# Two-layer hybrid decoder trunk on eight cores: attention tiles of both heads' queries of one class, and low parts of the query weights on VectorE

## The chip, the cores and the metric

The kernel runs on the eight cores of one Trainium2 chip. Every core computes 128 of the 1024 output positions and exchanges nothing with the others. The metric is the device time of the slowest core in microseconds (us); a lower one is better.

## The reference, cut to what matters

The model width is 1024, there are 16 heads of 64 numbers, and 1024 positions, all in float32. Layer 0 is a convolution module (a gated product, a causal depthwise convolution of width 31 over 2048 channels, a LayerNorm over channels, a SiLU gate `z`, an output projection). Behind it one shared pair of keys and values is made. Layer 1 is the attention that the change is about:

```python
proj = u @ w_in                                   # (S, 4 * 1024): three query groups and a gate
for g, (window, dil) in enumerate(((128, 1), (512, 4), (2048, 16))):
    q = rope_partial(rmsnorm(q_all[:, :, g], q_g[g]), pos)
    o, lse = dilated_attention(q, k_sh, v_sh, window // dil, dil)
    outs.append(o); lses.append(lse)
wts = softmax(stack(lses), axis=0)
o = einsum('gbsh,gbshd->bshd', wts, stack(outs))
return (o * silu(gate)) @ w_out
```

A query at position t sees, in group g, the keys at distances 0, dil, ..., window. Merging the groups by their denominators is the same as one softmax over all scores of the three groups together, and so the kernel does it: the exponentials of the groups are added where they meet on a key, and divided by one sum.

## The kernel before, in words

**Stages.** Each core keeps 704 key positions (`NK`; 512 of its own parity and 192 of the other) and its 128 queries. It runs the gated product and the convolution channel block by channel block (16 blocks of 128 channels), with the blocks of z between and behind them, then the LayerNorm and the output projection, the embedding gate, the value projection (six token tiles `TOKENS` of up to 128 positions), the keys, and the heads (16 heads, two to a pair). A short output stage ends it.

**Weights.** A float32 weight block of 128 x 1024 is brought in by a DMA of SyncE (`W_raw`, three buffers), rounded by ScalarE to a high part (`W_hi`, line 958, four buffers), and GpSimd subtracts the two for a low part (`W_lo`, line 485). TensorE multiplies high by high, high by low and low by high. `w_split` counts the low parts in the order of the blocks; SyncE waits for it before it fills a buffer again, and ScalarE waits for the block four places back to be used.

**The convolution's end.** VectorE makes 23 of the 31 taps in PSUM (line 1516). The other eight are made on ScalarE (`side_products`, line 1048) and added up by GpSimd (`add_products`, line 518), in three stages of 2, 3 and 2 products (`STAGES`) behind the first. ScalarE also takes each z out of PSUM (`z_out`, line 1071), and TensorE's next block but one of z waits for that. GpSimd sums channels and squares (`add_channel`, lines 526 and 530). Two products with a matrix of ones make the mean and the mean square out of them.

**The heads.** The order is written out by hand on each engine. For a pair of heads, TensorE projects the pair's queries and gates two pairs ahead (`project`, four weight blocks, two of them per head, 12 instructions of 512 columns per head, line 801). VectorE and ScalarE make the gate, the rotation and the norm of the queries (`query`), TensorE turns them (`turn_queries`, line 827) and ScalarE copies them out (`query_copy`). For each head s:
- `scores(s)` (line 838): three products of the head's 64 rows of queries by 384, 384 and 512 key columns, 1280 in all;
- `maxima(s)` (line 1673): VectorE takes each group out of PSUM with a mask and the query's norm, and keeps the lowest;
- `exps(s)` (line 1301): one exponential over 1280 columns on ScalarE, with the sum;
- `add_groups(s)` (lines 1682 to 1687): two additions of groups and a reciprocal of the sum;
- `turn_probs(s)` (line 850): six transposes, copied out by ScalarE (`copy_turned`, line 1308);
- for a pair, `gate_scale` (line 1697): the gates by the reciprocals, two products of 64 columns on VectorE, turned by `turn_gates` and copied by `gate_copy`; then `weigh_values` (line 860), six products with 256 columns; `output` (line 1706) multiplies by the gates.
In between, VectorE rotates the last two key blocks one step at a time (`KEY_STEPS`: heads 0 to 9, one step each, lines 1729 to 1741), and ScalarE makes the high parts of two blocks per head (`query_weights_hi(s + 1)`, right behind `exps(s)`), whose low parts GpSimd makes. TensorE's order in an odd head is scores, turned queries of the next pair, values of the pair before, turned probabilities of the head before, projection; in an even head it is scores, turned probabilities, turned gates, projection. In the last four heads pieces of the output projection (`EARLY_OUT`) stand in place of the query projection.

## Time and profile before

| what | us |
|---|---|
| median of 3 runs | 1031.86 |
| the runs, lowest to highest | 1029.88 to 1036.92 |
| the profiled execution's own time | 1030.07 |
| its span on the slowest core, from the first to the last instruction | 1028.3 |
| spans of the eight cores | 1022.8 to 1028.3 |

The rows further down come from the slowest core of this one execution. A time at a row's start counts from the start of the span, and the number behind it is a duration. "x6" at the end of a row says that it merges six instructions. What stands in square brackets is the idle time of the engine ahead of the row and what ended it. PE is TensorE, PEld its weight loads, DVE VectorE, ACT ScalarE, POOL GpSimd, SP SyncE. A matmul's end is modelled, so a row's duration can reach a little over the start of the next.

### The profile page before, as it was taken

What the parts mean: (1) busy time and instruction counts of PE and PEld (TensorE: products, weight loads), DVE (VectorE), ACT (ScalarE), POOL (GpSimd) and SP (SyncE); (2) the same over time, 40 slices, a digit from 0 to 9 for tenths busy, and PEclk for the clock granted to TensorE, in tenths of its full rate; (3) what the DMA queues carried; (4) which work ended last, traced back from release to release, by engine and by line L of the source; (5) the groups of instructions that cost most, each with busy time, mean ns of one, the idle gap of its engine ahead of it and who ended that gap; (6) DMA issues with size and microseconds to landing.
All of it is one profiled execution on the core that took longest, in us unless ns stands there. A gap on an engine that the chain in (4) does not pass through costs nothing.

```text
span 1028.3 us, 12770 instructions; the slowest of 8 cores (1022.8 to 1028.3 us)
## 1 busy us (share of the span) xinstructions
PE 995.4 (97%) x4918; PEld 846.5 (82%) x4918; DVE 736.6 (72%) x881; ACT 468.7 (46%) x622; POOL 615.9 (60%) x345
## 2 busy tenths in 40 slices
PE   7999999999999999899899999999999999899998
PEld 6787888788788788899899999899778997566553
DVE  6986999999999999996994102867310587888631
ACT  7466555455556455435650002423212447666432
POOL 1058888888888888866875544545442365657100
PEclk8999999999999999999999999999999999999999
DMA  8312112112121121256782222122221224444461
GB/s 269 95 37 81 44 56 80 42 55 62 42 69 49 41 76 41 81 153 185 202 242 83 63 78 66 41 82 63 62 62 41 83 83 140 126 123 131 152 205 45
DMA packets 29004, 95.90 MB, mean 93 GB/s; under 512 B 3472, under 2 KB 3984, under 8 KB 28944
## 3 DMA queue, kind: packets, MB, share of 16 engines
q1 hardware_dynamic: 22752, 79.43, 25.9%
q10 hardware_dynamic: 6192, 15.67, 5.0%
q8 instruction: 39, 0.64, 0.3%
q14 instruction: 21, 0.17, 0.1%
HBM read 88.79 MB, written 6.29 MB: 92 GB/s over the span
## 4 chain that ended last, share of the span: by engine, by line
PE 46%; DVE 30%; POOL 11%; issue 8%; ACT 4%; DMA 1%; ACTq 0%; DVEq 0%; SPq 0%; POOLq 0%
PE psum L608 27%; DVE psum L1516 19%; PE psum L765 6%; POOL part L518 6%; POOL W_lo L485 3%; PE psum L878 3%; PE psum L801 2%; PE psum L860 2%; PE psum L838 2%; PE psum L629 1%; ACT W_hi L958 1%; DVE YR L1553 1%; DVE Y L1549 1%; DVE Y L1520 1%; DVE UK L1412 1%
## 5 line engine op out<-in xcount | busy, mean ns | idle before, releaser
L485 POOL TENSOR_TENSOR W_lo<-W_raw,W_hi 128x1024 fp32r<-128x1024 f32 x117 | 299.7, 2568 | 160.5 <-ACT W_hi L958 157.9
L608 PE MATMUL psum<-U,W_hi 128*128 128x512 f32 (+1 forms) x1536 | 382.1, 371 | 12.9 <-ACT TMP L1071 4.3
L1516 DVE SCALAR_TENSOR_TENSOR psum<-glu,vecs,psum 128x720 f32<-128x720 f32 x351 | 341.4, 973 | 19.6 <-issue 7.5
L608 PEld LDWEIGHTS psum<-U,W_hi 128*128 128x128 f32 x1536 | 279.8, 190 | 57.8 <-ACT TMP L1071 4.6
L518 POOL TENSOR_TENSOR part<-part,prod 128x720 f32<-128x720 f32 x112 | 195.8, 1748 | 61.5 <-ACT prod L1048 50.6
L608 PE MATMUL psum<-U,W_lo 128*128 128x512 f32 (+1 forms) x768 | 221.3, 370 | 0.0
L608 PEld LDWEIGHTS psum<-U,W_lo 128*128 128x128 f32 x768 | 142.1, 190 | 20.3
L608 PE MATMUL psum<-UK,W_hi 128*128 128x352 f32 x512 | 115.7, 328 | 7.7 <-DVE YR L1553 2.4
L1048 ACT ACTIVATE prod<-glu,vecs 128x720 f32<-128x720 f32 x112 | 97.5, 891 | 49.3 <-POOL part L518 49.3
L958 ACT ACTIVATE W_hi<-W_raw 128x1024 fp32r<-128x1024 f32 x91 | 94.2, 1048 | 8.1 <-DMA W_raw<-in_w 8.0
L608 PEld LDWEIGHTS psum<-UK,W_hi 128*128 128x128 f32 x512 | 88.3, 191 | 9.8 <-DVE YR L1553 3.2
L608 PE MATMUL psum<-UK,W_lo 128*128 128x352 f32 x384 | 93.5, 325 | 0.0
L494 POOL TENSOR_TENSOR zero<-zero 128x1 f32<-128x1 f32 x31 | 7.9, 256 | 119.5 <-PE psum L608 70.2
L608 PEld LDWEIGHTS psum<-UK,W_lo 128*128 128x128 f32 x384 | 67.6, 190 | 0.0
L1056 ACT ACTIVATE psum<-part 128x720 f32<-128x720 f32 x15 | 11.6, 776 | 114.7 <-DVE Y L1520 79.0
L608 PE MATMUL psum<-YR,W_hi 128*128 128x352 f32 x256 | 62.0, 323 | 0.0
L1582 DVE TENSOR_TENSOR H<-H,psum 128x704 f32<-128x704 f32 x8 | 7.0, 887 | 74.8 <-PE psum L608 74.6
L1623 DVE TENSOR_TENSOR k_square<-k_square,SIG 128x704 f32<-128x704 f32 x8 | 7.1, 892 | 55.1 <-ACT k_square L1324 55.1
L608 PEld LDWEIGHTS psum<-YR,W_hi 128*128 128x128 f32 x256 | 44.6, 189 | 0.0
L838 PE MATMUL psum<-keys,qT 64*128 64x384 f32 (+1 forms) x96 | 38.6, 535 | 0.0
L765 PE MATMUL psum<-W_hi,V_hi 128*128 128x512 f32 (+1 forms) x96 | 37.8, 394 | 0.0
L765 PE MATMUL psum<-W_hi,V_lo 128*128 128x512 f32 (+1 forms) x96 | 37.4, 390 | 0.0
(196 smaller groups left out, 1409.3 us busy)
## 6 DMA issues: line engine op xcount, KB each, us to landing
W_raw<-in_w SPq DMA_DIRECT2D x122, 512.0 KB, 3.7
W<-in_w SPq DMA_DIRECT2D x18, 512.0 KB, 5.8
z_dram<-TMP ACTq DMA_DIRECT2D x16, 352.0 KB, 3.7
XF<-in_xT SPq DMA_DIRECT2D x7, 512.0 KB, 12.0
H<-z_dram ACTq DMA_DIRECT2D x8, 352.0 KB, 8.0
H<-in_xkT ACTq DMA_DIRECT2D x8, 352.0 KB, 8.2
cos<-z_dram ACTq DMA_DIRECT2D x4, 352.0 KB, 4.4
sin<-z_dram ACTq DMA_DIRECT2D x4, 352.0 KB, 6.3
```

The source lines that it names most:

```text
L485: pool.tensor_tensor(W_lo[:, n % PARTS, :], W_raw[:, n % RAWS, :], W_hi[:, n % PARTS, :].bitcast(F32), ALU.subtract).then_inc(w_split, 1)
L518: pool.tensor_tensor(part[:, c % 2, :], part[:, c % 2, :], prod[:, g % 2, :], ALU.add).then_inc(part_add, 1)
L608: last = pe.matmul(acc[:, to:to + n_cols], w[:, n % PARTS, cols], xs, start=start and j == 0, stop=stop and j == 2)
L765: last = pe.matmul(bank(V_BANKS[t])[0:tn, :], x[:, k, t0:t0 + tn], w[:, n % PARTS, cols], start=k == 0 and j == 0, stop=k == KT - 1 and j ...
L801: last = pe.matmul(QP[pair % 2], x[:, k, :], w[:, n % PARTS, cols], start=k == 0 and i == 0, stop=k == KT - 1 and i == 2)
L838: pe.matmul(SC[g], qT[rows, pair % 2, g, :], ks, start=True, stop=True, skip_group_check=True).then_inc(sc_ready, 1)
L860: last = pe.matmul(PVO, v_tile(t)[0:tn, pair * P:(pair + 1) * P], probT[0:tn, :, t * P:(t + 1) * P], start=t == 0, stop=t == TILES - 1, sk ...
L878: last = pe.matmul(accs[h], x, W1[:, n % SLOTS1, h * BANK:(h + 1) * BANK], start=start, stop=stop, skip_group_check=True)
L958: act.activation(W_hi[:, n % PARTS, :], W_raw[:, n % RAWS, :], ACT.Copy).then_inc(w_hi_act, 1)
L1048: act.activation(prod[:, g % 2, :], tap(c % 2, k), ACT.Copy, scale=vec(V_CW + c * TAPS + k)).then_inc(prod_ready, 1)
L1056: act.activation(CONV, part[:, c % 2, :], ACT.Copy).then_inc(conv_seed, 1)
L1516: dve.scalar_tensor_tensor(out=CONV, in0=src, scalar=vec(V_CW + c * TAPS + j), in1=CONV, op0=ALU.mult, op1=ALU.add).then_inc(conv_step, 1)
```

## The change

**Tiles.** A score tile now holds 128 queries of another kind: the 64 queries of one class (every second position) of both heads of a pair, instead of the 128 queries of one head. The two groups with a step reach only the keys of the queries' own class, so a tile takes 384 + 192 + 256 = 832 columns. To keep the heads apart, `qT` holds two blocks with zeros in the other head's rows, and a product runs over all 128 rows. The masks are kept for each class (`masks`, and `masks_b` for the far keys of the second class, loaded ahead of the value projection). The token tiles of values are those of the classes: the first two take every second position.

**Behind the scores.** The norm of the queries is applied before they are turned (`query_scale`, a product of 384 columns on VectorE). `add_groups` adds half as many columns, copies 32, and makes a diagonal matrix of the reciprocals (`diag`, 128 columns). `turn_probs` multiplies five blocks by that diagonal, as plain products, in place of six transposes. `gate_scale` is gone; the gates are turned as they are.

**Low parts.** In heads 0 to 10 VectorE makes the low part of the second of the head's two blocks (`query_low`, behind `output` and ahead of `rotate`), GpSimd that of the first; each waits for the other's count. ScalarE has another order in even heads: the root of the next pair's norms and the copies stand ahead of the high parts.

**The convolution's last channel.** ScalarE's `z_out` of the second z of the trail stands ahead of the last five side products, and GpSimd adds the products of stage two ahead of the channel sums.

```diff
+DVE_QUERY = [AT_KQ["q", (s + 1) // 2 + 2, (s + 1) % 2 * 2 + 1] for s in range(HEADS - 5)]
...
+                if n == AT_KQ["q", 1, 3]:
+                    pool.wait_ge(gemm_done, AT_KQ["k", PAIRS - 1] + 1)
+                    pool.memset(qT[:, :, :, :, :].rearrange("p b c g n -> p (b c g n)"), 0.0).then_inc(qt_zero, 1)
+                    pool.memset(prob[:, :, 0:OPEN], 0.0).then_inc(qt_zero, 1)
+                if n in DVE_QUERY:
+                    continue
+                if n - 1 in DVE_QUERY:
+
+                    pool.wait_ge(w_split, n)
...
-                                last = pe.matmul(bank(V_BANKS[t])[0:tn, :], x[:, k, t0:t0 + tn], w[:, n % PARTS, cols],
+                                last = pe.matmul(bank(V_BANKS[t])[0:tn, :], tokens(x[:, k, :], t), w[:, n % PARTS, cols],
...
-                pe.wait_ge(q_ready, 2 * (pair + 1))
+                pe.wait_ge(q_scaled, pair + 1)
...
-                for g, ks in enumerate((k_rows[:, FAR:NK], k_rows[:, MID:OWN], k_rows[:, 0:OWN])):
+                for g, cols in enumerate((slice(FAR, NK), slice(MID + c, OWN, CLASSES), slice(c, OWN, CLASSES))):
...
-                    pe.matmul(SC[g], qT[rows, pair % 2, g, :], ks, start=True, stop=True,
+                    pe.matmul(SC[g], qT[:, pair % 2, c, g, :], keys[:, pair, cols], start=True, stop=True,
...
-                    last = pe.transpose(PT[0:tn, t * P:(t + 1) * P], prob[:, s % 2, src:src + tn], ident[:, :])
+
+                pe.wait_ge(diag_set, s + 1)
+                pr, by = prob[:, s % 2, :], diag[:, s % 2, :]
+                near = OPEN + G2C
+                for block, (at0, n) in enumerate([(near + j * P, P) for j in range(NEAR_TILES)] + [(OPEN, P), (0, OPEN)]):
+                    last = pe.matmul(PT[0:n, block * P:(block + 1) * P], pr[:, at0:at0 + n], by, start=True, stop=True,
+                                     skip_group_check=True)
...
-                if c < CT - 1:
-                    side_products(c, *STAGES[1])
+                if c == CT - 1:
+                    z_out(Z_LAST[1], z_bank(1))
+                side_products(c, *STAGES[1])
...
+                    query_log(0)
+                    query_exp(0)
...
-                query_weights_hi(s + 1)
-                if s:
-                    copy_turned(s - 1)
-                if hh == 0 and pair >= 1:
-                    gate_copy(pair - 1)
-
                 if hh == 0 and pair + 1 < PAIRS:
                     query_log(pair + 1)
                     query_exp(pair + 1)
+                if hh:
+                    query_weights_hi(s + 1)
+                if s:
+                    copy_turned(s - 1)
+                if hh == 0:
+                    if pair >= 1:
+                        gate_copy(pair - 1)
+                    query_weights_hi(s + 1)
...
+            def query_scale(pair):
+
+                dve.wait_ge(q_root, pair + 1)
+                dve.wait_ge(q_ready, 2 * (pair + 1))
+                dve.tensor_tensor(by_head(qtok), by_head(qtok), r6[:, pair % 3, :].unsqueeze(2).broadcast_to(
+                    [P, 2 * GROUPS, HEAD]), ALU.mult).then_inc(q_scaled, 1)
...
+                dve.tensor_scalar(diag[:, s % 2, :], ident[:, :], linv[:, s % 2:s % 2 + 1], None,
+                                  ALU.mult).then_inc(diag_set, 1)
+
+            def query_low(n):
+                dve.wait_ge(w_hi_act, ACT_HI.index(n) + 1)
+                dve.wait_ge(w_split, n)
+                dve.tensor_tensor(W_lo[:, n % PARTS, :], W_raw[:, n % RAWS, :], W_hi[:, n % PARTS, :].bitcast(F32),
+                                  ALU.subtract).then_inc(w_split, 1)
...
+            query_scale(0)
...
-                if s % 2:
-                    gate_scale(s // 2)
-                    if s >= 3:
-                        output(s // 2 - 1)
+                if s % 2 == 0 and s // 2 + 1 < PAIRS:
+                    query_scale(s // 2 + 1)
+                if s % 2 and s >= 3:
+                    output(s // 2 - 1)
+                if s < len(DVE_QUERY):
+                    query_low(DVE_QUERY[s])
```

What the change moves on the engines stands below as lists of instructions in their order, with the line of the kernel, the tiles and the semaphores waited for; no time is in them. First VectorE in an odd head (head 3), from its last masked pass to the next head's first, before:

```order
L1673 ISA small 128x1
L1682 TENSOR_TENSOR prob<-prob 128x384 [waits p_exp]
L1685 RECIPROCAL linv<-small 128x1 [waits gl_ready]
L1687 TENSOR_TENSOR prob<-prob 128x192 [waits p_step]
L1697 TENSOR_SCALAR gl<-sg,linv 128x64 [waits l_step,gate_ready]
L1697 TENSOR_SCALAR gl<-sg,linv 128x64
L1706 TENSOR_TENSOR oT<-psum,glT 64x128 [waits gt_copied,o_ready]
L1706 TENSOR_TENSOR oT<-psum,glT 64x128
L1738 TENSOR_TENSOR shuf<-shuf,sin 128x704 [waits k_step]
L1673 ISA prob,small<-psum,masks,r_77 128x384 [waits pt_ready,sc_ready,p_exp,q_root]
```

The same stretch in the changed kernel:

```order
L1736 ISA small 128x1
L1744 TENSOR_TENSOR prob<-prob 128x192 [waits p_exp]
L1746 RECIPROCAL linv<-small 128x1
L1750 COPY prob<-prob 128x32 [waits p_step]
L1752 TENSOR_TENSOR prob<-prob 128x96
L1754 TENSOR_SCALAR diag<-ident,linv 128x128 [waits l_step]
L1769 TENSOR_TENSOR oT<-psum,glT 64x2x64 [waits gt_copied,o_ready]
L1769 TENSOR_TENSOR oT<-psum,glT 64x2x64
L1760 TENSOR_TENSOR W_lo<-W_raw,W_hi 128x1024 [waits w_split,w_hi_act]
L1802 TENSOR_TENSOR shuf<-shuf,sin 128x704 [waits k_step]
L1736 ISA prob,small<-psum,masks,eps_d 128x384 [waits sc_ready,pt_ready,p_exp]
```

The two products `gl` are gone, `diag` has come in, and `W_lo`, with waits for GpSimd's count and ScalarE's high part, stands between `output` and the next head's first masked pass.

ScalarE in an even head, from the exponentials to the next pair's copied queries, before:

```order
L1301 ACTIVATE prob,small<-prob,small 128x1280 [waits l_step,sc_masked]
L958 ACTIVATE W_hi<-W_raw 128x1024 [waits gemm_done,w_in2]
L958 ACTIVATE W_hi<-W_raw 128x1024 [waits gemm_done,w_in0]
L1308 ACTIVATE probT<-psum 128x768 [waits pt_ready]
L1314 ACTIVATE glT<-psum 128x128 [waits gt_ready]
L1282 ACTIVATE r_77<-r_77,eps_d 128x6 [waits q_sum]
L1288 ACTIVATE r_77<-r_77 128x6 [waits q_log]
L1292 ACTIVATE qT<-psum 128x384 [waits qt_ready]
```

The same stretch in the changed kernel:

```order
L1351 ACTIVATE prob,small<-prob,small 128x832 [waits l_step,sc_masked]
L1327 ACTIVATE r_77<-r_77,eps_d 128x6 [waits q_sum]
L1333 ACTIVATE r_77<-r_77 128x6 [waits q_log]
L1358 ACTIVATE probT<-psum 128x640 [waits pt_ready]
L1364 ACTIVATE glT<-psum 128x128 [waits gt_ready]
L1002 ACTIVATE W_hi<-W_raw 128x1024 [waits gemm_done,w_in2]
L1002 ACTIVATE W_hi<-W_raw 128x1024 [waits gemm_done,w_in0]
L1341 ACTIVATE qT<-psum 64x6x64 [waits qt_ready]
L1341 ACTIVATE qT<-psum 64x6x64
```

The two high parts moved from the place right behind the exponentials to the end of the head, and the copy of the queries became two.

ScalarE at the convolution's last channel, before (`part` is that channel's first product, `TMP` a z that is taken out of PSUM):

```order
L1040 ACTIVATE part<-glu,vecs 128x720 [waits glu_halo,conv_seed]
L1048 ACTIVATE prod<-glu,vecs 128x720 [waits part_add] x2
L1062 ACTIVATE R<-Y 128x704 [waits sq_add,y_ready]
L1048 ACTIVATE prod<-glu,vecs 128x720 [waits part_add] x3
L1071 ACTIVATE TMP<-psum 128x704 [waits z_stored,gemm_done]
L958 ACTIVATE W_hi<-W_raw 128x1024 [waits gemm_done,w_in0]
L1074 DMA z_dram<-TMP 128x704 [waits z_ready]
L1048 ACTIVATE prod<-glu,vecs 128x720 [waits part_add] x2
```

The same in the changed kernel:

```order
L1084 ACTIVATE part<-glu,vecs 128x720 [waits glu_halo,conv_seed]
L1092 ACTIVATE prod<-glu,vecs 128x720 [waits part_add] x2
L1106 ACTIVATE R<-Y 128x704 [waits sq_add,y_ready]
L1115 ACTIVATE TMP<-psum 128x704 [waits z_stored,gemm_done]
L1002 ACTIVATE W_hi<-W_raw 128x1024 [waits gemm_done,w_in0]
L1118 DMA z_dram<-TMP 128x704 [waits z_ready]
L1092 ACTIVATE prod<-glu,vecs 128x720 [waits part_add] x5
```

The second z of the trail is taken out ahead of five products instead of between three and two of them.

## Rows read from the trace of the kernel before

**Rows 1.** Busy time by stretches: us, then each engine's busy time, TensorE's granted clock.
```profile
core 3: us, PE busy (x) PEld busy (x) DVE busy (x) ACT busy (x) POOL busy (x), PEclk, DMA share, GB/s
867.86:968.23 100.37, 94.93 (x375) 62.20 (x374) 81.86 (x178) 61.33 (x106) 57.10 (x24) 0.95 0.42 131
431.60:435.93 4.33, 0.00 (x2) 0.00 (x1) 4.15 (x6) 1.59 (x3) 4.19 (x3) 0.84 0.40 121
435.93:441.37 5.44, 5.44 (x18) 5.44 (x19) 5.26 (x6) 3.51 (x5) 5.30 (x4) 0.50 0.19 72
```

**Rows 2.** Timeline of TensorE, heads 4 to 7: start, duration, instruction.
```profile
900.42 2.41 PE L838 MATMUL psum<-keys,qT 64*128 64x384 f32 x6
902.77 0.87 PE L850 MATMUL psum<-ident,prob 128*128 128x128 f32 x6
...
909.20 2.32 PE L860 MATMUL psum<-probT,v_many 128*128 128x256 f32 x10
...
915.68 2.41 PE L838 MATMUL psum<-keys,qT 64*128 64x384 f32 x6
...
925.69 4.08 PE L860 MATMUL psum<-probT,v_many 128*128 128x256 f32 x10 [1.07 <-ACT probT L1308]
```

**Rows 3.** Timeline of VectorE and ScalarE around head 5.
```profile
906.59 0.89 DVE L1741 TENSOR_TENSOR keys<-keys,shuf 128x704 f32<-128x704 f32 x1
...
907.45 0.78 ACT L1308 ACTIVATE probT<-psum 128x768 f32<-128x768 f32 x1
907.56 0.62 DVE L1673 CUSTOM_DVE_ANT_0 prob<-psum,masks,r 128x384 f32<-128x384 f32 x1
...
908.30 0.29 ACT L1282 ACTIVATE r<-r,eps_d 128x6 f32<-128x6 f32 x1
...
908.62 0.21 ACT L1288 ACTIVATE r<-r 128x6 f32<-128x6 f32 x1
...
910.02 1.36 ACT L1301 ACTIVATE prob<-prob,small 128x1280 f32<-128x1280 f32 x1
...
911.38 1.04 ACT L958 ACTIVATE W_hi<-W_raw 128x1024 fp32r<-128x1024 f32 x1
```

**Rows 4.** Timeline of GpSimd and VectorE where both work.
```profile
896.24 4.71 POOL L485 TENSOR_TENSOR W_lo<-W_raw,W_hi 128x1024 fp32r<-128x1024 f32 x2 [1.04 <-ACT W_hi L958]
...
899.23 2.48 DVE L1738 TENSOR_TENSOR shuf<-shuf,sin 128x704 f32<-128x704 f32 x1
...
912.73 4.72 DVE L1697 TENSOR_SCALAR gl<-sg,linv 128x64 f32<-128x64 f32 x2
```

**Rows 5.** Groups by shape in the heads: count, busy us, mean ns, idle before.
```profile
L1673 DVE CUSTOM_DVE_ANT_0 prob<-psum,masks,small 128x512 f32<-128x512 f32 x16 | 13.0, 810 | 2.3
L1673 DVE CUSTOM_DVE_ANT_0 prob<-psum,masks,small 128x384 f32<-128x384 f32 x16 | 10.8, 677 | 2.3
```

**Rows 6.** VectorE's low parts at the program's start: least, median, most ns.
```profile
L1443 DVE TENSOR_TENSOR W_lo<-W_raw,W_hi x5: 1161/1221/1225, 8.8 to 60.0; 128x1024 fp32r<-128x1024 f32 x5
```

**Rows 7.** Timelines of ScalarE, GpSimd and VectorE ahead of the first head.
```profile
862.72 3.14 ACT L958 ACTIVATE W_hi<-W_raw 128x1024 fp32r<-128x1024 f32 x3
...
863.86 7.03 POOL L485 TENSOR_TENSOR W_lo<-W_raw,W_hi 128x1024 fp32r<-128x1024 f32 x3 [2.88 <-ACT W_hi L958]
...
868.93 0.62 DVE L1673 CUSTOM_DVE_ANT_0 prob<-psum,masks,r 128x384 f32<-128x384 f32 x1 [3.52 <-PE psum L838]
```

**Rows 8.** Timelines at the convolution's end: ScalarE, GpSimd, TensorE.
```profile
469.72 0.76 ACT L1071 ACTIVATE TMP<-psum 128x704 f32<-128x704 f32 x1 [0.79 <-PE psum L608]
...
469.85 1.71 POOL L530 TENSOR_TENSOR sum_sq<-sum_sq,R 128x704 f32<-128x704 f32 x1
...
475.55 1.35 PE L629 MATMUL psum<-sum_sq,ones_c 128*128 128x352 f32 x4
```

**Rows 9.** A piece of the chain of waits in the value projection.
```profile
743.33 40.95 PE psum L765 x180
```

**Rows 10.** Weight loads in the costliest groups of the page.
```profile
L608 PEld LDWEIGHTS psum<-U,W_hi 128*128 128x128 f32 x1536 | 279.8, 190 | 57.8 <-ACT TMP L1071 4.6
```

More of the change, by code:

```diff
@@ L57 @@
 G2W = OWN
-MASKS = NEAR + G1W + G2W
-TOKENS = [(t, min(P, NK - t)) for t in range(0, NK, P)]
+CLASSES = 2
+G1C, G2C, FARC = G1W // CLASSES, G2W // CLASSES, FAR // CLASSES
+ROWC = P // CLASSES
+MASKS = NEAR + G1C + G2C
+MASKS_A = CLASSES * NEAR + G1C + G2C
+REST = FARC - P
+OPEN = CLASSES * REST
+NEAR_TILES = NEAR // P
+TOKENS = ([(slice(c, CLASSES * P, CLASSES), P) for c in range(CLASSES)] +
+          [(slice(FAR + j * P, FAR + (j + 1) * P), P) for j in range(NEAR_TILES)] + [(slice(CLASSES * P, FAR), CLASSES * REST)])
 TILES = len(TOKENS)
+BLOCKS_P = NEAR_TILES + 2
 SIDE = 8
@@ L1859 @@
         qcs = np.concatenate([np.cos(qa), np.cos(qa), -np.sin(qa), np.sin(qa)], axis=1)
-        masks = []
-        for (window, step), reach in zip(WINDOWS, (keys[FAR:], keys[MID:OWN], keys[:OWN])):
-            dist = queries[:, None] - reach[None, :]
-            seen = (dist >= 0) & (dist <= window) & (dist % step == 0) & (reach >= 0)[None, :]
-            masks.append(np.where(seen, f(0), f(1e30)))
+        near, far = [], []
+        for c in range(CLASSES):
+            rows = np.tile(queries[c::CLASSES], 2)
+            for (window, step), reach, to in zip(WINDOWS, (keys[FAR:], keys[MID + c:OWN:CLASSES], keys[c:OWN:CLASSES]),
+                                                 (near, far, far)):
+                dist = rows[:, None] - reach[None, :]
+                seen = (dist >= 0) & (dist <= window) & (dist % step == 0) & (reach >= 0)[None, :]
+                to.append(np.where(seen, f(0), f(1e30)))
+        masks = near + far
         arrays = {
```

147 lines of the change are left out of this document (79 added, 68 removed).

## The prediction

> **What bounds the kernel now.** I read four views, in this order: the busy time by stretches, TensorE's timeline in the head stage, one head on VectorE, ScalarE and GpSimd, and the costs by shape. The stretches come first [rows 1]: between the first scores and those of head 12 TensorE is busy 94.93 of 100.37 us and VectorE 81.86, so the stage leans on TensorE. The timeline says how [rows 2]. An undisturbed pair of heads takes 15.26 us (900.42 to 915.68), and nothing in it is idle; the mean pair takes 100.37/6 = 16.73. The surplus comes from pairs in which TensorE waits for a copy that was late because VectorE was: at 925.69 it had waited 1.07 us for `probT`, and ten instructions then took 4.08 instead of 2.32. VectorE is late because two 64-column products `gl` took 4.72 us, and a product of two SBUF tiles 2.48 instead of 0.89 [rows 3], while GpSimd was making low parts [rows 4]. So three things share the bound: TensorE's work, VectorE's chain, and GpSimd in VectorE's way.
>
> The Trainium skill ("SBUF — State Buffer", Who interferes with whom) says that a VectorE instruction with two SBUF inputs waits for a GpSimd instruction that reads SBUF, for its whole length. By that rule the trace agrees: 2.48 - 0.89 = 1.59 us is the rest of a running low part.
>
> **TensorE's work per pair.** Scores: 1280 columns take 2.41 us [rows 2], 1.88 ns a column. A tile has 832 now, 448 fewer: -0.84 a head. Turning: six transposes take 0.87. They become five fp32 products with a diagonal, two instructions each. The nearest row has 256 columns and takes 2.32/10 = 0.23 per instruction; with 128 columns that is 0.115 if columns decide and 0.23 if they don't, so 1.15 to 2.3 a head. I take the first with a little for the ends, 1.3: +0.43. Values: four of twelve instructions are halved, -0.46 a pair. Sum: 15.26 - 1.68 + 0.86 - 0.46 = 14.0 us a pair.
>
> The Trainium skill ("TensorE: Matmul & The Clock Gate", Terms) calls the transpose mode four times faster for fp32, which speaks against this edit. By that rule the turning would cost the upper end, 2.3 us a head instead of 1.3; no row here shows a product with a diagonal.
>
> **VectorE's chain per head.** This is the term that I think decides. `query_low` of a block stands in VectorE's order ahead of the next head's `maxima`, and waits for GpSimd's low part of the block before it, which waits for ScalarE's high part, which stands behind this head's `exps`. So one head after another runs through all four engines' steps with nothing beside. From the first pass of `maxima`:
> - `maxima` to the start of the exponentials: 2.46 now (907.56 to 910.02 [rows 3]); 448 columns fewer at (810 - 677)/128 = 1.04 ns [rows 5]: 1.99.
> - The exponentials: 1.36 (910.02 to 911.38), some 0.46 less for 832 columns, at about the same 1.04 ns: 0.90.
> - In even heads only, the logarithm and root of six columns, 0.53 (908.30 to the end at 908.83), then the copies of the turned probabilities and gates, 0.85 (907.45 to 908.30) less 0.13 for 128 columns: 1.25.
> - `W_hi` of the first block: 1.04, GpSimd's low part 4.71/2 = 2.36 [rows 4], and two handovers of 0.07.
> - VectorE's low part: 1.16 to 1.22 [rows 6], start to next a little less: 1.16.
> - One step of `rotate`, 0.89, start to next 0.83.
> Even head 9.67, odd head 8.42, a pair 18.1 us. That is more than TensorE's 14.0, and more than the 16.73 that a pair takes now. `add_groups`, `query_scale`, the diagonals and `output` lie in the time in which VectorE waits for GpSimd (2.8 us in even heads, 2 in odd), so they cost nothing; nor do they meet GpSimd's instruction, since it starts after them. The stall at `gl` goes with the function. Bounds: 0.25 us a head either way, 2.7 in all. ScalarE's second `W_hi`, the DMA of the blocks and `query_copy`, which becomes two copies, are done before they are asked for.
>
> **The start.** `turn_queries(0)` now waits for `query_scale(0)`, which waits for ScalarE's root, now behind three high parts: 862.72 + 3.14 + 0.53 = 866.35. GpSimd is then in the second of three low parts (863.86, 7.03 us [rows 7]), until 868.55. `query_scale` has two SBUF inputs, so I let it wait: ready at 869.1, turned 869.5, copied 870.5. The block of projection behind it ends at 870.95; scores at 871.2 against 867.86, and head 0's first pass 1.07 later, at 872.3 against 868.93. If it slips in ahead of GpSimd, all this is 2.3 us earlier. The two memsets fall while GpSimd waits anyway.
>
> **Through to the end.** Head 11's first pass: 872.3, plus six even (58.0) and five odd heads (42.1), less one `rotate` (0.83), plus 0.25 for head 0, where the copy of `hq` stands in for the others: 971.8. Only then is the last block there: 1.4 us of projection, 0.3 to the scores of head 12, 973.5 against 968.23, so **+5.3**. Behind it `query_low` is over and TensorE decides again: scores of four heads -3.36, four turnings +1.72, values of two pairs -0.92, a wait for head 11's diagonal +0.4: **-2.1**. The last turning (+0.43) and values (-0.46) cancel. If a turning costs 2.3, five of them add 5 us.
>
> **The last channel of the convolution.** ScalarE's copy of the second z of the trail moves ahead of five products. TensorE waits for it now, 4.33 us idle [rows 1], and then 5.44 us at half clock (0.50, the 1.2 GHz level), 2.7 of them lost: 7 us of a visible stall go. I count nothing for it. The channel sums on GpSimd end at 469.85 + 1.71 = 471.56 [rows 8], set by VectorE's convolution, which the edit doesn't move. TensorE now stands idle ahead of the sum's product, for about 4.5 us, and so again behind it at half clock: the squares' product, now at 475.55, comes at about 475.7. **+0.2**; -0.8 if the clock stays up (then ScalarE's copy at 469.72 bounds), +1.0 if worse.
>
> **Value projection.** Two of six tiles read their stationary operand with a step of two. No row has such a load. A dense load runs beside the matmul, and 180 instructions take 40.95 us [rows 9], 0.2275 each. Dearer by nothing up to a load: below 0.2275 it is hidden; as a rival below. I take 0.
>
> **Sum.** 5.3 - 2.1 + 0.2 = 3.4 us. Against the profiled execution's 1030.07 (span 1028.3, 1.8 us around it) that is 1033.5. The median shown, 1031.86, is 1.8 higher; I stay with the execution's own.
>
> **Rivals.**
> 1. *VectorE's chain doesn't bind* (slack that I don't see hides GpSimd's low part); TensorE's 14.0 a pair counts. For it: TensorE busy 95%. Against: the order on VectorE leaves no way around the wait. Scores(0) at 871.2, first pair 11.6 without values, five of 14.0: head 12 at 952.8, -15.4, then -2.1 and +0.2: 1012.8 us. Chance 0.12.
> 2. *Slower, by the clock.* In each pair TensorE waits about 2.5 us for `query_scale` and 1.1 for a block. After 4.33 us idle it ran 5.44 us at 0.50 [rows 1]. Slack in a pair is 18.1 - 14.0 = 4.1; two such phases lose up to 5.4 and add 1.3, plus the first turnings of the tail, so 5.5 pairs x 1.3 + 1.5 = 8.6: 1042. It decides from the point at which both waits in a pair pull the clock down. Against: shorter idle times than 4.33. Chance 0.10.
> 3. *Strided loads in the value projection.* If such a load takes twice a dense one's recorded 0.19 us [rows 10], 0.38, it sets the pace from 0.2275 on: 96 of 288 instructions by 0.15 are 14.6 us: 1048. Chance 0.06.
> 4. *The change doesn't do what it says*: the blocks alternate, but the lock at the `diag` product replaces the one at `gl`. The odd heads' product starts 0.35 us ahead of GpSimd's instruction. If it misses, TensorE gets the turning 2.4 us later, still inside its slack: under 1 us in all, so inside my own case.
>
> **How the numbers follow.** My case has 0.72: the sum with its bounds (start -2.3, chain 2.7 either way, trail -1.0 to +0.8, turning up to +5), 1027 to 1041. A measurement of this kernel tells about 1% (10.3 us) from no change. Rival 1 is faster by that, 0.12, and 0.02 of my own case; rival 3 (0.06), half of rival 2 (0.05) and 0.03 of my own are slower; the rest, 0.72, is within. The range 1024 to 1043 leaves out rivals 1 and 3 and the edges.
>
> **What would show it.** Right: VectorE idle before `query_low`, released by GpSimd's `W_lo`, 2 to 3 us in each of heads 0 to 10; first passes about 9.7 and 8.4 us apart; TensorE idle before the turned queries of odd heads; scores(12) near 973; z's gemms end 7 us earlier with the normalization where it was. Wrong: pairs of under 16 us, or VectorE's low parts behind no wait. Step by step: a turning over 1.5 us, or scores over 1.65 us, show the column prices wrong; `query_scale(0)` under 1 us the start.

## The result and the profile after

The change makes the kernel slower by 1%: 1041.59 us (median of 9 runs) against 1030.01 (median of 9), ratio 1.0101 with a 95% interval of 1.0077 to 1.0124. The profiled execution of the changed kernel took 1041.59 us and that of the kernel before 1030.07. The forecast was 1033.5 with a range of 1024 to 1043, so the measured time lies within the range, 1.4 us from its upper end. It is not the slowest core alone that lost: over the eight cores the mean span went from 1025.5 to 1034.6.

In some executions of the experiments below one die ran at a lower clock from end to end; they are therefore compared by the mean span of cores 0 to 3, over all executions in which these were undisturbed, and by stretches of the trace. By that measure the kernel before has 1025.3 to 1026.5 us beside each group of experiments and the changed kernel 1034.3.

Where the time went, read from TensorE's timeline (first product of values, last sum of key squares, first scores, scores of head 12, end), in us after minus before:

| stretch | forecast | slowest cores | mean of the eight |
|---|---|---|---|
| up to the first product of values | +0.2 | +0.6 | +1.2 |
| values and keys | 0 | +0.9 | +0.9 |
| last sum of key squares to first scores | +3.3 | +4.3 | +1.9 |
| first scores to those of head 12 | +2.0 | +6.5 | +6.5 |
| from there to the end | -2.1 | -1.5 | -1.5 |
| sum | +3.4 | +10.8 | +9.1 |

Two thirds of the loss are in the heads. The busy time by stretches of the changed kernel, slowest core; the second row is a piece of the first:

```profile
core 1: us, PE busy (x) PEld busy (x) DVE busy (x) ACT busy (x) POOL busy (x), PEclk, DMA share, GB/s
873.65:980.55 106.90, 89.81 (x419) 68.07 (x417) 66.67 (x207) 57.95 (x111) 25.86 (x11) 0.95 0.37 112
972.00:976.00 4.00, 4.00 (x15) 3.10 (x13) 1.52 (x2) 1.68 (x3) 2.35 (x1) 0.57 0.14 12
```

TensorE has less work than before (89.81 against 94.93 us, [rows 1]), and so have VectorE (66.67 against 81.86), ScalarE (57.95 against 61.33) and GpSimd (25.86 against 57.10), yet the stretch is 6.5 us longer. No engine is full; they wait for one another in turn. The waits of the same stretch (in a row "A <- B", A waits for B) say in which order:

```profile
engine line waited for: us in total, times, longest us
POOL W_lo L514 <- ACT W_hi L1002: 75.9, 11, 7.6
ACT prob L1351 <- DVE small L1736: 46.8, 12, 4.7
DVE W_lo L1760 <- POOL W_lo L514: 28.0, 11, 2.9
...
PE psum L888 <- ACT probT L1358: 9.9, 5, 3.1
...
PE psum L864 <- DVE qtok L1717: 6.8, 5, 2.1
```

GpSimd waits for ScalarE, ScalarE for VectorE and VectorE for GpSimd, 11 or 12 times each: a ring that is gone round once a head. VectorE's part of it in heads 6 and 7 (timeline; the first masked pass of each head is the row with 128x384):

```profile
929.75 0.62 DVE L1736 CUSTOM_DVE_ANT_0 prob<-psum,masks,eps_d 128x384 f32<-128x384 f32 x1
...
934.12 0.55 DVE L1717 TENSOR_TENSOR qtok<-qtok,r 128x384 f32<-128x384 f32 x1
937.55 1.23 DVE L1760 TENSOR_TENSOR W_lo<-W_raw,W_hi 128x1024 fp32r<-128x1024 f32 x1 [2.88 <-POOL W_lo L514]
938.70 0.89 DVE L1796 TENSOR_TENSOR keys<-turned_k,cos 128x704 f32<-128x704 f32 x1
939.50 0.61 DVE L1736 CUSTOM_DVE_ANT_0 prob<-psum,masks,eps_d 128x384 f32<-128x384 f32 x1
```

ScalarE in the same head:

```profile
931.74 0.99 ACT L1351 ACTIVATE prob<-prob,small 128x832 f32<-128x832 f32 x1 [3.65 <-DVE small L1736]
...
932.73 0.28 ACT L1327 ACTIVATE r<-r,eps_d 128x6 f32<-128x6 f32 x1
...
933.16 0.69 ACT L1358 ACTIVATE probT<-psum 128x640 f32<-128x640 f32 x1
...
933.90 2.00 ACT L1002 ACTIVATE W_hi<-W_raw 128x1024 fp32r<-128x1024 f32 x2
```

and GpSimd:

```profile
935.10 2.35 POOL L514 TENSOR_TENSOR W_lo<-W_raw,W_hi 128x1024 fp32r<-128x1024 f32 x1 [7.51 <-ACT W_hi L1002]
```

Read in order of time this is one chain: 1.99 us of masked passes (929.75 to 931.74), 0.99 of exponentials, 1.17 of root and copies, 1.20 from the start of the high part to GpSimd's start, 2.45 from there to VectorE's low part, 1.15 of that low part, then 0.80 of rotation. Together they are 9.75 us, and VectorE stands idle for 2.88 of them. TensorE's pieces of a head, and its waits (timeline):

```profile
932.77 1.60 PE L873 MATMUL psum<-keys,qT 128*128 128x384 f32 x6
934.82 0.52 PE L864 MATMUL psum<-ident,qtok 128*128 128x128 f32 x3 [0.45 <-DVE qtok L1717]
...
937.63 1.52 PE L888 MATMUL psum<-diag,prob 128*128 128x128 f32 x10
...
971.75 0.52 PE L864 MATMUL psum<-ident,qtok 128*128 128x128 f32 x3 [1.96 <-DVE qtok L1717]
972.10 2.40 PE L900 MATMUL psum<-probT,v_many 128*128 128x256 f32 x6
```

The scores of head 7 were computed at 932.77 and VectorE took up the first of them at 939.50: TensorE is 6.7 us ahead, so its own work doesn't set the pace here.

### The profile page after: what moved, and what is told of

It is laid out like the page before. It is cut to its first block, busy times and chain, and to the rows that moved or that the text cites. A ratio compares the mean times of both kernels' runs of the same rounds, so it can differ in the third digit from the quotient of the medians.

```text
span 1039.1 us, 12942 instructions; the slowest of 8 cores (1031.4 to 1039.1 us)
## 1 busy us (share of the span) xinstructions
PE 990.9 (95%) x4982; PEld 857.3 (83%) x4982; DVE 720.7 (69%) x916; ACT 464.0 (45%) x630; POOL 589.7 (57%) x336
## 4 chain that ended last, share of the span: by engine, by line
PE 36%; DVE 31%; POOL 15%; issue 10%; ACT 5%; DMA 1%; ACTq 0%; DVEq 0%; SPq 0%; POOLq 0%
PE psum L645 22%; DVE psum L1568 19%; POOL part L547 7%; POOL W_lo L514 7%; PE psum L802 6%; PE psum L922 3%; ACT W_hi L1002 2%; PE psum L666 1%; DMA W_raw<-in_w 1%; DVE prob L1736 1%; PE psum L838 1%; DVE YR L1605 1%; DVE Y L1601 1%; DVE Y L1572 1%; DVE UK L1464 1%
## 5 line engine op out<-in xcount | busy, mean ns | idle before, releaser
L514 POOL TENSOR_TENSOR W_lo<-W_raw,W_hi 128x1024 fp32r<-128x1024 f32 x106 | 271.5, 2565 | 191.1 <-ACT W_hi L1002 188.4
L547 POOL TENSOR_TENSOR part<-part,prod 128x720 f32<-128x720 f32 x112 | 195.6, 1747 | 61.9 <-ACT prod L1092 50.7
L1100 ACT ACTIVATE psum<-part 128x720 f32<-128x720 f32 x15 | 11.7, 777 | 121.3 <-DVE Y L1572 87.5
L1351 ACT ACTIVATE prob<-prob,small 128x832 f32<-128x832 f32 x16 | 15.8, 990 | 54.9 <-DVE small L1736 54.9
```

Of the source, the lines that this page charges most:

```text
L514: pool.tensor_tensor(W_lo[:, n % PARTS, :], W_raw[:, n % RAWS, :], W_hi[:, n % PARTS, :].bitcast(F32), ALU.subtract).then_inc(w_split, 1)
L547: pool.tensor_tensor(part[:, c % 2, :], part[:, c % 2, :], prod[:, g % 2, :], ALU.add).then_inc(part_add, 1)
L1100: act.activation(CONV, part[:, c % 2, :], ACT.Copy).then_inc(conv_seed, 1)
L1351: act.activation(prob[:, s % 2, OPEN:], prob[:, s % 2, OPEN:], ACT.Exp, bias=low, scale=-1.0, accum_out=small[:, 8 + s % 2:9 + s % 2]).the ...
```

## The experiments

**1. All low parts back on GpSimd** (`a_pool_low`).

```diff
-DVE_QUERY = [AT_KQ["q", (s + 1) // 2 + 2, (s + 1) % 2 * 2 + 1] for s in range(HEADS - 5)]
+DVE_QUERY = []
```

> The changed kernel with all low parts of the query weights back on GpSimd. Theory (VectorE's chain through the low parts bounds the heads): the wait of 2 to 3 us ahead of VectorE's low part goes, a pair of heads falls from 18.4 us to 14.5 to 16, and the whole from 1041.6 to about 1026 (1021 to 1033), under the kernel before. Rival (the tiles themselves, that is the products with the diagonal and the two copies of queries, carry the loss): a pair stays over 17.5 and the time over 1037. A second rival (GpSimd, 4.7 us a head again and in VectorE's way in its products of two SBUF tiles, takes the place of the wait): 16.5 to 17.5 a pair, 1030 to 1037.

First scores to head 12: 94.0 to 95.9 us on cores 0 to 3, against 105.2 to 106.9 in the changed kernel and 98.6 to 100.4 in the kernel before. Pairs take 14.7 to 16.8 us (the longest 5.64 + 11.14), some within the theory's 14.5 to 16 and some within the second rival's 16.5 to 17.5; the mean span is 1023.8, 10.5 below the changed kernel. So the low parts carry the loss, and the rest of the change gains, 2 us on the mean span. The theory has the time, and the second rival (whose 1030 to 1037 were too high) is right about why a pair isn't shorter: GpSimd is back in VectorE's way. VectorE's timeline in an odd head of this kernel:

```profile
922.81 0.61 DVE L1736 CUSTOM_DVE_ANT_0 prob<-psum,masks,eps_d 128x384 f32<-128x384 f32 x1
...
925.91 1.75 DVE L1744 TENSOR_TENSOR prob<-prob 128x192 f32<-128x192 f32 x1 [1.15 <-ACT prob L1351]
927.59 0.15 DVE L1746 RECIPROCAL linv<-small 128x1 f32<-128x1 f32 x1
927.70 2.25 DVE L1750 COPY prob<-prob 128x32 f32<-128x32 f32 x1
...
930.04 2.38 DVE L1754 TENSOR_SCALAR diag<-ident,linv 128x128 f32<-128x128 f32 x1
932.33 0.60 DVE L1769 TENSOR_TENSOR oT<-psum,glT 64x128 f32<-64x128 f32 x2
```

and GpSimd's, four low parts in one row:

```profile
922.45 9.88 POOL L514 TENSOR_TENSOR W_lo<-W_raw,W_hi 128x1024 fp32r<-128x1024 f32 x4 [6.84 <-ACT W_hi L1002]
```

Three instructions that take 0.35, 0.18 and 0.28 us in the changed kernel (L1744, L1750 and L1754) take 6.38 here. Each ends at the end of one of GpSimd's (922.45 plus 2.47 each: 927.4, 929.9, 932.3) or within 0.3 behind it. The masked pass, which has one input in PSUM, runs beside GpSimd at its usual 0.61.

**2. The low part on VectorE, but one head later** (`a_late_low`).

```diff
                 maxima(s)
+                if 1 <= s <= len(DVE_QUERY):
+                    query_low(DVE_QUERY[s - 1])
...
-                if s < len(DVE_QUERY):
-                    query_low(DVE_QUERY[s])
```

> The changed kernel with VectorE's low part one head later, behind the next head's masked passes, where GpSimd's low part has long been done. Theory (what costs is the wait at that place, not VectorE's 1.16 us): VectorE waits under 0.3 us ahead of each low part, a pair takes 14.4 to 15.5 us, the whole 1024 (1018 to 1030). Rival (TensorE then waits for the later low part, so the chain only moves): a pair over 17 us, over 1035.

86.4 to 87.5 us, 18.9 less than in the changed kernel; mean span 1014.6, 19.7 less. Pairs behind the first take 14.3 to 15.0. VectorE still makes the same eleven low parts of 1.22 us; only the wait ahead of them is nearly gone (0.5 at most, 2.3 in all, in place of 28.0). What costs is the wait, not the work.

**3. The low-part edit alone, on the kernel before** (`b_low`).

```diff
...
                         output(s // 2 - 1)
+                if s < len(DVE_QUERY):
+                    query_low(DVE_QUERY[s])
                 if s in KEY_STEPS:
```

> The kernel before with the low-part edit alone: VectorE makes every second low part, ahead of the rotation step. Theory: the chain is masked passes 2.46, exponentials 1.36, high part 1.04, GpSimd 2.36, VectorE 1.16, rotation 0.83 and handovers, 9.35 a head, 18.7 a pair, against 16.45 on most cores: about +12 us, 1042 (1037 to 1047). Rival (the low-part edit costs nothing by itself and the tiles do): 1027 to 1033.

110.2 to 114.7 us against 98.6 to 100.4, a pair 19.0 (9.39 + 9.61); mean span 1038.7, 12.8 slower. Expected 18.7 and +12. Its VectorE timeline shows the same wait with the old tiles:

```profile
913.91 1.23 DVE L1751 TENSOR_TENSOR W_lo<-W_raw,W_hi 128x1024 fp32r<-128x1024 f32 x1 [2.51 <-POOL W_lo L486]
```

**4. ScalarE's order in even heads** (`a_act_order`).

```diff
...
+                query_weights_hi(s + 1, (0,))
                 if hh == 0 and pair + 1 < PAIRS:
                     query_log(pair + 1)
                     query_exp(pair + 1)
-                if hh:
-                    query_weights_hi(s + 1)
+                query_weights_hi(s + 1, (1,))
                 if s:
                     copy_turned(s - 1)
...
-                    query_weights_hi(s + 1)
```

> The changed kernel with ScalarE's order in even heads mended: first high part right behind the exponentials, then the root of the norms, then the second, then the copies. Theory: the 1.25 us ahead of the high part in even heads leave the chain, but the scaling of the queries now meets GpSimd's low part and is held till its end, 0.5 given back: an even head 9.8 to 9.0 us, the whole -4.5, 1037 (1034 to 1039). If VectorE's chain isn't the bound: 1041 to 1042.

VectorE's chain got shorter as expected, and the time didn't. Even heads take 8.93 us in place of 9.75, and head 11's first pass comes 97.8, 97.8, 96.9 and 99.3 us behind head 0's on cores 0 to 3, not 101.1. But the scores of head 12 come at 104.9, 104.9, 105.6 and 110.7 us behind the first scores, where the changed kernel has 105.3 on most cores, and the mean spans of the two executions are 1032.4 and 1035.4, either side of 1034.3. The waits of that kernel between first scores and head 12 say where to look:

```profile
PE psum L864 <- DVE qtok L1716: 14.9, 6, 4.0
...
DVE W_lo L1759 <- POOL W_lo L514: 10.9, 5, 2.5
```

VectorE's own idle time fell from 28.0 to 10.9, and TensorE waits 14.9 us for the scaled queries in place of 6.8. The scaling is not what GpSimd holds, as I had expected: from head 2 on it takes its usual 0.55. It is the diagonal just ahead of it that takes 2.41 to 2.45 in each of the even heads 2 to 10, and the scaling comes late behind it:

```profile
961.33 2.45 DVE L1753 TENSOR_SCALAR diag<-ident,linv 128x128 f32<-128x128 f32 x1
```

On core 3 TensorE ran at half clock behind such a wait (granted 0.50, the 1.2 GHz level, from 930.5 to 938.5 us). The products of values took 2.77 us in place of 1.46, and VectorE then waited for the next scores:

```profile
929.86 0.88 PE L864 MATMUL psum<-ident,qtok 128*128 128x128 f32 x3 [3.10 <-DVE qtok L1716]
930.53 2.77 PE L900 MATMUL psum<-probT,v_many 128*128 128x256 f32 x6
...
942.70 0.62 DVE L1735 CUSTOM_DVE_ANT_0 prob<-psum,masks,eps_d 128x384 f32<-128x384 f32 x1 [2.40 <-PE psum L873]
```

Head 7 took 11.1 us in place of 8.8 by VectorE's first passes, and the same happened once more on this core, behind a wait of 3.10 us at 967.55; the two account for its extra 5.8 us. Core 0 waited 3.10 us at the same place and kept the full clock (granted 1.00 from 928.5 to 936.5), so the wait alone doesn't decide. The expected 4.5 us didn't come because I had priced the hold for VectorE (0.5 us a pair) and not for TensorE behind it.

**5. The root ahead of the third high part** (`a_root`).

```diff
...
-                    query_weights_hi(0)
+                    query_weights_hi(0, (0,))
                     query_log(0)
                     query_exp(0)
+                    query_weights_hi(0, (1,))
```

> The changed kernel with the root of the first pair's norms on ScalarE ahead of the third high part instead of behind it. Theory (the start is late because that high part waits for a transfer, and the scaling of the queries then runs into GpSimd's low part): from the last sum of key squares to the first scores 4.7 us on all eight cores, where it is 4.7 on five and 8.3 on the others; the slowest core ends 3 us earlier, 1038; nothing else moves. Rival (only the scaling and the two copies in the path cost): still 8.3 on some cores, 1041 to 1042.

From the last sum of key squares to the first scores 4.67 to 4.69 us on cores 0 to 5; in the changed kernel 4.71 to 4.74 on five cores and 7.4, 8.3 and 8.5 on three, the slowest among them. The mean span of cores 0 to 3 goes from 1034.3 to 1032.2. This is the chain of waits of the changed kernel at that place, slowest core:

```profile
856.39 6.06 POOL W_lo L514 x2
862.47 4.84 DMA W_raw<-in_w
867.34 1.06 ACT W_hi L1002
868.39 0.20 ACT r L1327
868.61 0.22 ACT r L1333
868.83 0.02 issue
868.85 1.55 DVE qtok L1717
870.41 0.14 issue
870.54 0.87 PE psum L864 x3
871.41 2.40 PE psum L838 x6
873.81 1.45 PE psum L873 x6
```

The third high part needs a block whose transfer starts when GpSimd gives the buffer back. On the five quick cores the block is there in time (the third high part starts 0.94 us behind the second) and `query_scale` runs in 0.56 us. On the others the third high part starts 1.09 to 2.20 us behind the second, and `query_scale` then runs beside a low part of GpSimd and takes 1.55 to 2.66 us. On the slowest core it takes 1.55, and TensorE has stood idle for 3.81 us and then runs its six products in 2.40 instead of 1.40.

**6. Transposes in place of the products with the diagonal** (`a_transp`).

```diff
-                    last = pe.matmul(PT[0:n, block * P:(block + 1) * P], pr[:, at0:at0 + n], by, start=True, stop=True,
-                                     skip_group_check=True)
+                    last = pe.transpose(PT[0:n, block * P:(block + 1) * P], pr[:, at0:at0 + n], ident[:, :])
```

> The changed kernel with five transposes in place of the five products with the diagonal; it leaves out the division by the sums of the exponentials. Theory (TensorE has slack in the heads, VectorE's chain bounds them): the turning falls from 1.5 to about 0.75 us, the stretch from the first scores to those of head 12 stays within 1.5 us of 105.3, and the tail behind it gives back 5 x 0.75 = 3.8 at most: 1037 to 1040. Rival (TensorE's dearer turning is what the heads lost): the stretch falls by 12 x 0.75 = 9 us, the whole to 1029.

A turning takes 0.76 us in place of 1.52. The stretch takes 104.4 to 106.0 (105.2 to 106.9 before that edit), the tail (from the scores of head 12 to TensorE's last product) 49.4 to 50.7 in place of 53.9. The dearer turning costs the heads nothing where VectorE's ring decides, and 3.9 us behind them.

**7. The same edit where the ring is open** (`a_late_transp`, experiment 2 with 6).

> The changed kernel with the low part late and transposes in place of the products with the diagonal; it leaves out the division by the sums of the exponentials. Theory: with the wait gone TensorE decides, so the same edit that was worth nothing between the first scores and head 12 is worth most of 11 x 0.75 = 8 us now: 78 to 81 us in place of 86.5. Rival (VectorE decides, busy 76.6 of these 86.4 us): 84 to 86.5.

85.2 to 85.9, not 78 to 81: the rival is right. TensorE is busy in 84.4 of 86.4 us of experiment 2, and that had misled me. The busy times of the whole stretch, in experiment 2 and with transposes:

```profile
868.56:954.99 86.43, 84.41 (x418) 64.83 (x418) 76.55 (x207) 60.28 (x112) 31.32 (x13) 1.00 0.45 141
869.17:954.44 85.27, 75.91 (x364) 57.39 (x363) 76.51 (x207) 60.19 (x112) 31.26 (x13) 1.00 0.46 139
```

8.5 us less work of TensorE bought 1.2, and VectorE's 76.5 us stayed. So TensorE isn't the bound of that stretch; that VectorE is, and with what, is tested by experiment 10.

**8. Values read densely** (`a_dense_v`).

```diff
-                                last = pe.matmul(bank(V_BANKS[t])[0:tn, :], tokens(x[:, k, :], t), w[:, n % PARTS, cols],
+                                last = pe.matmul(bank(V_BANKS[t])[0:tn, :], x[:, k, t * P:t * P + tn], w[:, n % PARTS, cols],
```

> The changed kernel with the value projection's token tiles read densely; it leaves out the sorting of tokens by class, so that values stand at other positions than the masks mean. Theory (a load with a step of two costs about 9 ns more than a dense one, and the product behind it waits for it): the first product of values to the last sum of key squares takes 147.1 us, as in the kernel before, instead of 148.0; nothing else moves, 1040.7. Rival (the 0.9 us come from something else in that stretch): 148.0.

147.2 us on four cores, against 148.0 in the changed kernel and 147.1 before. In the changed kernel the loads of the value projection last up to 197 ns (source line of the projection: least, median, most):

```profile
L802 PEld LDWEIGHTS psum<-W_hi,V_hi x96: 133/188/197, 717.2 to 784.6; 128*128 128x128 f32 x80, 128*64 128x64 f32 x16
```

**9. The end of the convolution as before** (`a_no_trail`). On ScalarE, and the channel sums on GpSimd likewise:

```diff
-                if c == CT - 1:
-                    z_out(Z_LAST[1], z_bank(1))
-                side_products(c, *STAGES[1])
+                if c < CT - 1:
+                    side_products(c, *STAGES[1])
```

> The changed kernel with the end of the convolution as before: the second z taken out between the side products, and the channel sums in their old places. Theory (that edit moves nothing that bounds): the product over the mean comes back to 472 to 473 us instead of 470 to 471, that over the squares stays at 475.3, within 0.5, and the first product of values stays at 715 to 717. Rival (the edit is worth several us, or costs them): the first product of values moves by more than 1.5 us on the mean of the cores.

On the mean of cores 0 to 5 the product over the sum comes at 471.3, the product over the squares at 474.4 (473.4 to 475.7), the first product of values at 714.7. In the changed kernel these are 470.4, 475.7 and 716.4, in the kernel before 472.3, 475.4 and 715.2. The sum's product came back by half of what was expected, the squares moved by 1.2 and not by 0.5 at most, and the values by 1.7, which is past the 1.5 that was to speak for the rival. But this is one execution, and in the nine other kernels here that have the edit the squares come at 474.7 to 475.7 on the mean and the values at 714.5 to 717.9. The spread between kernels with the same code up to there is as large as the difference, so this run doesn't show that the edit is worth or costs anything.

**10. Both mends together, and then GpSimd moved off the diagonal** (`a_late_root` is experiments 2 and 5; `a_late_root_odd` adds the diff below; `b_late_low` is the late low part on the kernel before).

> The changed kernel with both mends: VectorE's low part behind the next head's masked passes, and the root of the first norms ahead of the third high part. Theory: first scores 4.7 us behind the last sum of key squares on all cores, 86.5 us from there to head 12, 53.9 behind it; with values starting at 717 at the latest that ends at 1015 to 1016, a time of 1017 to 1018 where the kernel before has 1030, a ratio of 0.985 to 0.99.

1017.83 us, ratio 0.9873 (0.9854 to 0.9893): the loss of 1% has become a gain of 1.3%. All eight cores have 4.7 us at the start and 86.4 to 87.2 in the stretch, as expected.

> The kernel before with the low-part edit alone, at the later place (behind the next head's masked passes). Theory: VectorE waits for nothing there, GpSimd has half as many low parts to get in VectorE's way, and TensorE's 15.3 us a pair decide: first scores to head 12 in 92 to 95 us against 98.7, the time 4 to 6 us under the kernel before, ratio 0.994 to 0.997. The tiles then are worth the rest of what both mends together bring. Rival (VectorE's 1.16 us and its two products gl fill the head): 97 to 100 us.

Ratio 0.9983 (0.9948 to 1.0017), no difference; 96.7 to 96.8 us on five of eight cores (94.9 to 100.1 on all), closer to the rival's 97 to 100 than to the 92 to 95 of the theory. TensorE waits there for VectorE's low part (1.59 us in one wait), and single products of two SBUF tiles are held for 2.44 and 2.64. So the tiles, with ScalarE's order that came with them, are worth 10 us of the stretch when the low parts are late (96.7 to 86.6), 7.5 when they are early (113.1 to 105.6) and 3.9 with GpSimd alone (99.1 to 95.2).

```diff
...
-                if hh:
-                    query_weights_hi(s + 1)
                 if s:
                     copy_turned(s - 1)
-                if hh == 0:
-                    if pair >= 1:
-                        gate_copy(pair - 1)
-                    query_weights_hi(s + 1)
+                if hh == 0 and pair >= 1:
+                    gate_copy(pair - 1)
+                query_weights_hi(s + 1)
```

> Both mends, and in odd heads ScalarE copies the turned probabilities before it makes the high parts, so that GpSimd's low part starts some 1.4 us later. Theory (in the mended kernel VectorE decides, not TensorE: in each odd head its diagonal takes 2.46 us instead of 0.28, held by GpSimd's low part, which starts just ahead of it): the diagonal takes 0.28 us, an odd head's first pass comes 6.1 to 7.2 us after an even one's instead of 8.15, and first scores to head 12 take 82 to 85 us in place of 86.5; 1013 to 1016. Rivals: GpSimd meets the next product of two SBUF tiles instead (the rotation), and nothing is gained, 86 to 87; or TensorE now waits for the later low part, 85 to 87.

The diagonal in `a_late_root`, odd head, VectorE's timeline:

```profile
925.92 2.45 DVE L1755 TENSOR_SCALAR diag<-ident,linv 128x128 f32<-128x128 f32 x1
```

with GpSimd's low part starting 0.03 us ahead of it:

```profile
925.89 2.40 POOL L514 TENSOR_TENSOR W_lo<-W_raw,W_hi 128x1024 fp32r<-128x1024 f32 x1 [1.86 <-ACT W_hi L1002]
```

In `a_late_root_odd` all sixteen diagonals take 0.28 to 0.29 us (the tile's instructions: least, median, most). Then follow the window from first scores to head 12 and the longest wait of VectorE in it:

```profile
L1752 DVE TENSOR_SCALAR diag<-ident,linv x16: 278/280/292, 874.9 to 975.9; 128x128 f32<-128x128 f32 x16
```

```profile
869.82:953.41 83.59, 82.94 (x418) 65.16 (x418) 66.19 (x207) 60.14 (x112) 31.88 (x13) 1.00 0.47 148
...
DVE prob L1734 <- PE psum L873: 10.6, 6, 2.7
```

83.6 us on all four cores, 3.0 less; mean span of cores 0 to 3 1010.6 against 1014.4 and, for the kernel before in the same runs, 1025.6. The odd heads take 7.58 us in place of 8.12, not the 6.1 to 7.2 expected. TensorE is busy in 82.94 of 83.59, and VectorE now waits 10.6 us for its scores, where it waited 3.2 in `a_late_root`: this points to TensorE as the bound now, but no run here takes work off TensorE in this kernel. Over all eight cores the time is 1024.97, ratio 0.9925 (0.9881 to 0.997); that is the time of cores 6 and 7, and the gain of the edit is read from cores 0 to 3 alone.

## Why the prediction was right and where it missed

**The side and the mechanism.** That the low parts close a ring through VectorE, GpSimd and ScalarE, that the ring and not TensorE sets the pace of the heads, and that it is longer than what it replaces, is what the trace shows and what experiments 1, 2, 3 and 6 test from four sides. VectorE's waits are 2 to 2.9 us in each of heads 0 to 10, pairs take 18.4 (18.1 forecast), the stall at `gl` is gone. The time was 8 us too low: a loss of 3.4 us was forecast, and the span of the slowest core grew by 10.8. The prediction's own case with its bounds ended at 1041; the range held because it also had room for half of the rival of the clock, which is luck as far as the size goes. The 8 us in the prediction's terms:

- *VectorE's chain.* Even heads 9.75 (9.67 forecast), odd 8.55 to 8.77 (8.42): 0.09 more for the exponentials, and 0.07 to 0.09 more from the start of the high part to GpSimd's. The rotation step takes 0.80 to 1.01 in place of 0.83, and in even heads root and copies take 0.08 less. From head 0's first pass to head 11's 101.1 us instead of 99.5: **+1.6**, within the bounds given.
- *From head 11's first pass to the scores of head 12.* This is the step that failed. I had TensorE there with half of a projection left, 1.7 us. It had waited for the scaled queries (1.96 us), and then had values, a turning and all twelve instructions of the projection to do: 4.93 us on the slowest core, 3.3 on the seven others. That is **+3.2** on the slowest core and **+1.6** on the others. On the slowest core the granted clock was 0.57 from 972 to 976 us, behind that idle time, and the same products of values took 2.40 where they take 1.46 elsewhere; on core 0, behind a wait of 2.04 us at 949.49, they took 1.46.
- *The base.* The rows were of the slowest core, whose stretch took 100.4 us; on six of the eight cores it takes 98.6 to 98.8. The loss per pair is larger than a comparison with that core's 16.73 suggests, but core against core the stretch lost the same 6.5.
- *The start.* Forecast +3.3, or 1.0 if the scaling slipped in ahead of GpSimd. Both happen, +0.7 on five cores and +3.4 to +4.4 on three. That the third high part waits for a transfer was not seen; experiment 5 shows that it decides which of the two it is.
- *TensorE's work.* Scores 1.60 (1.57 forecast). Turning 1.52 (1.3 forecast, and over the 1.5 that the prediction had named as showing the price wrong, if barely). The tail gave back 1.5 instead of 2.1. The Trainium skill ("TensorE: Matmul & The Clock Gate", Terms) calls the transpose mode four times faster for fp32; here 1.52 against 0.76 us for the same five blocks is a factor of 2, and the measurement decides. The 2.3 us that the prediction took for that rule was its own upper end; four times the 0.87 us of six transposes, for five blocks, is an estimate of 2.9.
- *The convolution.* TensorE's stall of 4.33 us is gone and z's products end at 464.7; it then idles 5.18 us ahead of the sum's product (4.5 forecast), which it makes at half speed, 2.68 instead of 1.34. The squares' product came 0.25 us later on the mean of the cores (+0.2 forecast). The first product of values came 1.2 later on the mean, and experiment 9 shows that this much is within the spread between kernels. In the changed kernel's timeline:

```profile
469.92 2.68 PE L666 MATMUL psum<-GLU,ones_c 128*128 128x352 f32 x4 [5.18 <-POOL GLU L555]
475.12 1.35 PE L666 MATMUL psum<-sum_sq,ones_c 128*128 128x352 f32 x4
```

- *The value projection.* Taken as 0, measured **+0.9** (148.0 against 147.1 from the first product of values to the last sum of key squares); experiment 8 gives back 0.8 of it. Rival 3 had the right place and 17 times its size.

**The rivals.** Rival 1 (the chain doesn't bind) is refuted by experiments 2 and 6. Rival 2 (the clock) is in the profile, granted 0.95 in the stretch as before [rows 1], 1.00 with the wait gone, but lies mostly in TensorE's slack; it shows in the 1.6 us above, and in experiment 4, where the waits are longer. Rival 4 (the lock moves to the diagonal) is not there in the changed kernel, where all diagonals take 0.28, since VectorE's wait keeps the two apart; it appears in the even heads of experiment 4, in four odd heads of experiment 2 (2.41 to 2.46 us on core 0) and in experiment 10 (2.45 us). The Trainium skill ("SBUF — State Buffer", Who interferes with whom) counts `copy` and `tensor_scalar` among the VectorE operations that can take the ports shared with GpSimd, and says that whoever comes later is fully blocked; by that rule, the trace agrees: 2.25 for a copy of 32 columns and 2.38 for the diagonal in experiment 1.

**Left open.** Why TensorE's clock fell behind some waits and not behind others of the same length. Experiment 9 can't tell an effect of the convolution's edit of a microsecond or so from none.

## What to carry to other kernels

When work is split between two engines that count each other's results, look at where the second half stands in its engine's order: put right behind the point where the first half has only begun, it adds the first half's whole duration to that engine's chain, once per turn; one step later it was free here (113.1 against 96.7 us, 105.6 against 86.6). A longer stretch in which every one of the four engines has less to do (66.67 against 81.86 us on VectorE) is a sign of such a ring, and the waits grouped by engine and releaser name its members. And a stage whose busiest engine is busy 98% of the time (84.4 of 86.4 us) may still be bound by another: take work off the busy one and see (8.5 us less work, 1.2 us less time) before believing the number.

## What the runs showed of the hardware

- While GpSimd makes low parts back to back, a VectorE copy of 32 columns with a single input lasts 2.25 us instead of 0.18, and a product with a per-partition number 2.38 instead of 0.28; a masked pass, with one input in PSUM, keeps its 0.61. It works the other way too: GpSimd's low part takes 3.10 us instead of 2.35 where VectorE's product came first (`a_late_root`, three such rows of 3.09 to 3.10 in even heads).
- The diagonal product on VectorE that starts 0.03 us behind GpSimd's low part takes 2.45 us; where another order on ScalarE lets the low part start 1.40 us behind the diagonal, it takes 0.28.
- Behind the same 3.10 us of idle time TensorE ran 8 us at a granted clock of 0.50 on one core and of 1.00 on another (experiment 4).
- Stationary loads in the value projection last at most 196 to 198 ns where two of six tiles are read with a step of two, and at most 188 to 192 read densely; 288 products take 0.8 us longer in all.
- A float32 product of 128 columns with the diagonal takes 0.15 us an instruction, two instructions a block; a transpose of the same block takes 0.15 in all.
